# Prompt local attention: the multiplication by the inverse sums on ScalarE, the turn after three eighths of a tile

## What was changed

The four multiplications of a unit's exponentials by the inverse sums move from VectorE (`dve_probs`) to ScalarE (`act_probs`). VectorE keeps the sum and the reciprocal (`dve_inverse`) and signals them with the counter that also signals the maxima, now `max_inverse`. The turn is placed before chunk 3 instead of chunk 4. ScalarE's order within a tile becomes: multiplications of the last unit, copy of its turned probabilities, exponentials of the next unit. VectorE's becomes: reciprocal, mask and maxima of the next unit, output of the last unit.

```diff
--- before.py
+++ after.py
@@ -1072,20 +1072,24 @@
         self.pt = k.small("swa_pt", [P, 2, 4, P])
         self.mx, self.m, self.nm, self.d, self.den, self.es, self.r = (
             [k.small(f"swa_{n}{i}", [P, 4]) for i in range(2)] for n in ("mx", "m", "nm", "d", "den", "es", "r"))
-        (self.scores, self.masked, self.max_ready, self.exps, self.probs, self.turned, self.pt_ready, self.pv,
-         self.pv_free) = (k.counter(f"swa_{n}") for n in ("scores", "masked", "max", "exps", "probs", "turned", "pt",
+        (self.scores, self.masked, self.max_inverse, self.exps, self.probs, self.turned, self.pt_ready, self.pv,
+         self.pv_free) = (k.counter(f"swa_{n}") for n in ("scores", "masked", "max_inverse", "exps", "probs", "turned", "pt",
                                                          "pv", "pv_free"))
 
     def unit(self, tiles, u):
 
         t, units = self.first + u, 2 * NBLK
         if u:
-            follow(tiles, t - 1, lambda dve, n: self.dve_probs(dve, u - 1), lambda act, n: self.act_turned(act, u - 1))
-            inside(tiles, t, 4, lambda pe: self.pe_turn(pe, u - 1))
+            follow(tiles, t - 1, lambda dve, n: self.dve_inverse(dve, u - 1), lambda act, n: self.act_probs(act, u - 1))
+            inside(tiles, t, 3, lambda pe: self.pe_turn(pe, u - 1))
             inside(tiles, t, 7, lambda pe: self.pe_values(pe, u - 1))
         if u < units:
             inside(tiles, t, 0, lambda pe: self.pe_scores(pe, u))
-            follow(tiles, t - 1, lambda dve, n: self.dve_max(dve, u), lambda act, n: self.act_exps(act, u))
+            follow(tiles, t - 1, lambda dve, n: self.dve_max(dve, u))
+        if u:
+            follow(tiles, t - 1, None, lambda act, n: self.act_turned(act, u - 1))
+        if u < units:
+            follow(tiles, t - 1, None, lambda act, n: self.act_exps(act, u))
         if u:
             follow(tiles, t - 1, lambda dve, n: self.dve_out(dve, u - 1))
 
@@ -1147,15 +1151,19 @@
         k.dve_link(dve.tensor_reduce(self.mx[i][:, :], self.s[i][:, :, :], AX.X, ALU.max))
         k.dve_link(dve.scalar_tensor_tensor(head(self.m), head(self.mx), 0.125, sink, ALU.mult, ALU.max))
         dve.tensor_tensor(head(self.d), sink, head(self.m), ALU.subtract)
-        dve.tensor_scalar(self.nm[i][:, :], self.m[i][:, :], -1.0, None, ALU.mult).then_inc(self.max_ready.s, 1)
-
-    def dve_probs(self, dve, u):
-        k, s, r = self.k, self.s[u % 2][:, :, :], self.r[u % 2][:, :]
+        dve.tensor_scalar(self.nm[i][:, :], self.m[i][:, :], -1.0, None, ALU.mult).then_inc(self.max_inverse.s, 1)
+
+    def dve_inverse(self, dve, u):
+        k, r = self.k, self.r[u % 2][:, :]
         dve.wait_ge(self.exps.s, u + 1)
         k.dve_link(dve.tensor_tensor(r, self.den[u % 2][:, :], self.es[u % 2][:, :], ALU.add))
-        k.dve_link(dve.reciprocal(r, r))
+        dve.reciprocal(r, r).then_inc(self.max_inverse.s, 1)
+
+    def act_probs(self, act, u):
+        s = self.s[u % 2]
+        act.wait_ge(self.max_inverse.s, 2 * u + 2)
         for h in range(4):
-            ins = dve.tensor_scalar(s[:, h, :], s[:, h, :], r[:, h:h + 1], None, ALU.mult)
+            ins = act.activation(s[:, h, :], s[:, h, :], ACT.Copy, scale=self.r[u % 2][:, h:h + 1])
         ins.then_inc(self.probs.s, 1)
 
     def dve_out(self, dve, u):
@@ -1166,7 +1174,7 @@
 
     def act_exps(self, act, u):
         i = u % 2
-        act.wait_ge(self.max_ready.s, u + 1)
+        act.wait_ge(self.max_inverse.s, 2 * u + 1)
         for h in range(4):
             act.activation(self.s[i][:, h, :], self.s[i][:, h, :], ACT.Exp, scale=0.125, bias=self.nm[i][:, h:h + 1],
                            accum_out=self.den[i][:, h:h + 1])
```

## What the kernel has to compute

```python
def sink_probs(scores, valid, sink):
    s = jnp.where(valid, scores, NEG)
    m = jnp.maximum(jnp.max(s, axis=-1, keepdims=True), sink)
    p = jnp.exp(s - m)
    return p / (jnp.sum(p, axis=-1, keepdims=True) + jnp.exp(sink - m))

def swa_prompt(q, k, v, sinks):
    ...
    scores = jnp.einsum('bnqkgd,bnskd->bnkgqs', qb, kk) * (SW_HEAD_DIM ** -0.5)
    ...
    p = sink_probs(scores, valid, sink)
    o = jnp.einsum('bnkgqs,bnskd->bnqkgd', p, vv)
    return o.reshape(bsz, seq, SW_HEADS * SW_HEAD_DIM)
```

## The kernel as it stood

| what | value |
|---|---|
| time, median of 3 runs | 1888.58 us (1886.63 to 1896.49) |
| profiled execution, its own time | 1893.18 us |
| profiled execution, span | 1891.4 us |
| TensorE matmul busy | 1731.5 us (92% of the span) |
| VectorE busy | 823.9 us (44%) |
| ScalarE busy | 621.2 us (33%) |
| GpSimd busy | 590.7 us (31%) |
| mean granted TensorE clock | 0.939 |
| first and last start of the VectorE multiplication (L1158) | 101.0 and 173.5 us |

### Its profile

One profiled execution on the slowest core, in us unless ns is written; L12 is line 12 of the kernel. 1 busy time (PEld: TensorE's weight loads), 2 busy tenths in 40 slices (PEclk: granted clock), 3 DMA queues, 4 the chain that ended last, 5 costly groups with the idle time before them and its releaser, 6 DMA issues. The chain is left out here.

```text
span 1891.4 us, 31488 instructions
## 1 busy us (share of the span) xinstructions
PE 1731.5 (92%) x13521; PEld 1631.4 (86%) x13521; DVE 823.9 (44%) x1251; ACT 621.2 (33%) x1071; POOL 590.7 (31%) x268
## 2 busy tenths in 40 slices
PE   6999888997999999999999997766998899999998
PEld 5988557995999999999998887554997899999998
DVE  4776275534522111135974433658564622121211
ACT  3344203542433222232422221235444433132312
POOL 1322001530444444443432221001442244444442
PEclk9999577998999999999999889768998999999999
DMA  4221122453433333332322211354354233333332
GB/s 118 70 79 46 42 24 65 119 169 110 117 91 100 90 90 90 96 95 71 97 75 62 56 45 38 89 141 110 95 184 134 61 97 90 91 98 91 90 90 90
DMA packets 294588, 170.64 MB, mean 90 GB/s; under 512 B 18863, under 2 KB 281183, under 8 KB 294298
## 3 DMA queue, kind: packets, MB, share of 16 engines
q1 hardware_dynamic: 253016, 123.85, 23.7%
q10 hardware_dynamic: 41434, 44.79, 7.9%
HBM read 155.91 MB, written 13.84 MB: 90 GB/s over the span
## 5 line engine op out<-in xcount | busy, mean ns | idle before, releaser
L464 POOL TENSOR_TENSOR w_lo<-w_raw,w_hi 128x1024 fp32r<-128x1024 f32 (+2 forms) x264 | 590.5, 2237 | 1283.6 <-ACT w_hi L453 1283.5
L453 ACT ACTIVATE w_hi<-w_raw 128x1024 fp32r<-128x1024 f32 (+2 forms) x264 | 254.5, 964 | 865.4 <-PE banks L392 808.2
L392 PE MATMUL banks<-xn_hi,w_hi 128*128 128x264 f32 (+2 forms) x1920 | 487.6, 291 | 2.8 <-DVE x L667 2.0
L392 PE MATMUL banks<-xn_lo,w_hi 128*128 128x264 f32 (+2 forms) x1920 | 477.9, 285 | 0.0
L392 PEld LDWEIGHTS banks<-xn_hi,w_hi 128*128 128x128 f32 (+1 forms) x1920 | 365.5, 190 | 9.6 <-issue 5.5
L392 PEld LDWEIGHTS banks<-xn_lo,w_hi 128*128 128x128 f32 (+1 forms) x1920 | 365.5, 190 | 1.4
L392 PE MATMUL banks<-xn_hi,w_lo 128*128 128x264 f32 (+2 forms) x1920 | 269.3, 285 | 2.4 <-POOL w_lo L464 2.4
L392 PEld LDWEIGHTS banks<-xn_hi,w_lo 128*128 128x128 f32 (+1 forms) x1920 | 242.7, 188 | 8.4 <-issue 3.8
L392 PE MATMUL banks<-hid_hi,w_hi 128*128 128x256 f32 (+1 forms) x1024 | 249.3, 284 | 0.0
L392 PE MATMUL banks<-hid_lo,w_hi 128*128 128x256 f32 (+1 forms) x1024 | 249.1, 283 | 0.0
L516 DVE TENSOR_TENSOR x<-banks,x 128x520 f32<-128x520 f32 x104 | 72.5, 697 | 341.3 <-PE banks L392 341.3
(11 more groups left out here) (490 smaller groups left out, 2431.6 us busy)
## 6 DMA issues: line engine op xcount, KB each, us to landing
w_raw<-in_ffn_w SPq DMA_DIRECT2D x128, 512.0 KB, 4.0
w_raw<-in_odd_w_in SPq DMA_DIRECT2D x36, 512.0 KB, 3.8
kc<-in_cache_mem_k ACTq DMA_DIRECT2D x16, 512.0 KB, 8.4
vc<-in_cache_mem_v ACTq DMA_DIRECT2D x16, 512.0 KB, 7.4
w_raw<-in_even_w_in SPq DMA_DIRECT2D x14, 512.0 KB, 3.8
w_raw<-in_odd_w_out SPq DMA_DIRECT2D x24, 256.0 KB, 2.8
w_raw<-in_mem_wk SPq DMA_DIRECT2D x8, 512.0 KB, 3.8
w_raw<-in_mem_wq SPq DMA_DIRECT2D x8, 512.0 KB, 4.0
```

What stands on the lines that cost most here:

```text
L392: last = pe.matmul(out, (lo if part == "lo_hi" else hi)[:, kk, 0:m], (rl if part == "hi_lo" else rh)[:, row, c0:c1], start=kk == 0 and par ...
L453: act.activation(k.w_hi[n % RING][:, 0:t["nk"], 0:t["m"]], k.w_raw[n % RING][:, 0:t["nk"], 0:t["m"]], ACT.Copy).then_inc(k.w_hi_ready.s, 1)
L464: pool.tensor_tensor(k.w_lo[n % RING][:, view[0], view[1]], k.w_raw[n % RING][:, view[0], view[1]], k.w_hi[n % RING][:, view[0], view[1]]. ...
```

## Expected

The prediction took TensorE to bound the kernel where the change acts, other engines costing time only where it waits. Six waits 3.4, first unit 1.3 and clock chance 0.4 sum to 5.1 us of 1888.6: 1883.5 us, range 1879.0 to 1888.5.

## On the chip

The edit hardly moved the run time (-0.31%).

| | before | after |
|---|---|---|
| median | 1888.92 us (20 runs) | 1883.59 us (20 runs) |
| lowest to highest | 1884.95 to 1896.49 | 1879.06 to 1888.67 |
| profiled span | 1891.4 us | 1884.5 us |
| mean granted clock | 0.939 | 0.941 |
| VectorE busy | 823.9 us | 801.5 us |

The kernel is faster: the ratio is 0.9969 with a 95% interval of 0.9959 to 0.9979 (4.0 to 7.7 us), 5.3 us by the medians.

What follows compares the result with a forecast made beforehand.

Steps and rivals of the forecast that it cites:

- The probabilities are ready before the turn, and the waits of the ordinary tiles go: Stretch from 60 to 260 us: ScalarE has the probabilities at 133.3, TensorE comes at 133.5; six waits go, 3.4 us.
- ScalarE needs 0.5 us for each multiplication, 2.0 us for four: Ordinary tile: ScalarE, free from 131.22, does the four multiplications at an exponential's price and ends at 133.3.
- The first unit gains 1.3 us: First unit: it waits for the exponentials first and keeps a wait, but its multiplication shortens by 3.3 - 2.0 = 1.3 us.
- The turn can stand after 18 matmuls instead of 24, because the probabilities are there by then: Ordinary tile: TensorE comes to the earlier turn at 133.5 instead of about 134.25 and need not wait.
- The clock's fall behind the first unit's wait probably stays: After the first unit's wait: half-cut wait probably leaves the clock at 0.50 from 105 to 107 us; 0.4 us counted.
- The longer ScalarE work and the earlier maxima fit in: Within the tile: VectorE's maximum chain moves earlier, and ScalarE's 2.0 us more fit into its idle time.
- its strongest danger: At the earlier turn: probabilities late behind ScalarE's weight split, about 0.8 us in each of eight units, second clock drop, 1895 us.
- The sum: Whole kernel: 3.4 + 1.3 + 0.4 = 5.1 us of 1888.6, so 1883.5 us.
- The forecast's two terms of waits: TensorE's waits for the multiplication: 3.4 us for the six that go, 1.3 us for the first unit's shorter multiplication.
- the term of the later units: Units after the first: their six waits for VectorE's multiplication go, 3.4 us.

## Review

### Why the time came out as predicted, and which step failed

**The main cause.** The stretch spoken of here runs from the scores of the first attention unit to the first matmul of the next stage; the turn is the transposition of a unit's probabilities on TensorE, and an ordinary tile is the time from one turn to the next. In this stretch TensorE sets the pace, and in 7 of 8 units it waited at the turn for probabilities that VectorE was late with. VectorE was late because GpSimd held it: the four multiplications of 128x256 took 3.32 us beside GpSimd's subtraction. With the subtraction started after them, nothing else changed, they took 1.15 us and the kernel 1879.39 us against 1889.13. On ScalarE they took 1.71 us beside the same subtraction, and the ordinary tile went from 9.81 to 9.15 us. With the move to ScalarE alone, the turn left at a half of the tile, the kernel took 1882.37 us against 1889.13; with both changes it took 1883.59 us against 1888.92.

How the hold looks, in the first and in the third unit of the kernel before:

```profile
100.99 3.26 DVE L1158 TENSOR_SCALAR swa_s<-swa_s,swa_r 128x256 f32<-128x256 f32 x4
101.50 2.34 POOL L464 TENSOR_TENSOR w_lo<-w_raw,w_hi 128x1024 fp32r<-128x1024 f32 x1 [8.72 <-ACT w_hi L453]
...
122.14 1.14 DVE L1158 TENSOR_SCALAR swa_s<-swa_s,swa_r 128x256 f32<-128x256 f32 x4
123.28 2.40 POOL L464 TENSOR_TENSOR w_lo<-w_raw,w_hi 128x1024 fp32r<-128x1024 f32 x1 [8.56 <-ACT w_hi L453]
...
124.93 1.03 PE L1121 MATMUL banks<-const,swa_s 128*128 128x128 f32 x8
```

In the first unit VectorE started ahead of GpSimd, and the four, which are separate instructions, took 3.26 us all the same: the first two took 0.35 us each, and the third, which began at 101.52, just behind GpSimd's start, took 2.47 us and ended at 103.99, after GpSimd's end at 103.84. In the third unit GpSimd happened to start only when the four were done; they took 1.14 us, and this is the one turn of the kernel before that had no wait. So the hold goes with the overlap inside one and the same kernel too.

Not every VectorE operation is held: in the changed kernel the mask (1.23 us, which reads the matmul banks) and the maxima (1.22 us) ran beside GpSimd at nearly their usual 1.21 and 1.22 us. The Trainium skill, "SBUF — State Buffer", section "SBUF: two separate sides", says that VectorE and GpSimd have one port pair in common, an exclusive lock, and that "the other fully blocks"; it holds for a VectorE operation in a 2-port mode or with two SBUF inputs, and ScalarE's ports are its own. By that rule the move to ScalarE pays, and the traces agree: 3.32 us with GpSimd, 1.15 without, 1.71 on ScalarE. Which mode the multiplication ran in no run here shows.

**Point by point.**

- *The probabilities are ready before the turn, and the waits of the ordinary tiles go* (3.4 us forecast). Right, but the term was too small. The waits of the ordinary tiles are gone, and 0.37 us is left at the last turn. From the first to the last turn the kernel before took 69.59 us and the changed one 65.38, 4.21 us less; with the move alone, the turn left at its old place, it was 64.87, 4.72 us less. The forecast added the idle time of the matmuls, 0.43 us in an ordinary tile, but the tile became 0.66 us shorter. The weight loads, which run ahead of the matmuls, show it: they waited 0.64 us there, and 8.0 us in the seven waits together, against 6.6 us of the matmuls (us in total, times, longest us):

```profile
PEld banks L1121 <- DVE swa_s L1158: 8.0, 7, 3.4
```

- *ScalarE needs 0.5 us for each multiplication, 2.0 us for four.* Too high: 1.71 us measured. One takes 0.49 us, but each began 0.40 us behind the one before, ahead of its end. (From a start at 131.22 the forecast's 2.0 us lead to 133.2 and not to the 133.3 that it wrote; nothing hangs on that.)
- *The first unit gains 1.3 us.* The size came out, its turn came 1.24 us earlier in the stretch, but by two errors that cancel. The multiplications became 1.57 us shorter there (3.26 to 1.69) and not 1.3, and they started 0.33 us later in the stretch, at 101.26, as ScalarE first worked on its weight split (100.31 to 101.35).
- *The turn can stand after 18 matmuls instead of 24, because the probabilities are there by then.* The step that failed: the forecast took the earlier place as free and had no term for it. In the ordinary tiles it was free, as no turn waited there; in the first and the last unit the turn still waited. 6 matmuls that ran ahead of the turn now run behind it, so behind the last turn the stretch lasted 23.14 us instead of 22.39, 0.75 us given back, and the last turn waited 0.37 us where with the old place it waited for nothing. With the earlier place alone, the multiplication still on VectorE, the ordinary tile grew by 0.73 us and the kernel took 1894.78 us against 1889.13. With the move to ScalarE and the old place the stretch took 93.39 us, with both 94.66: the place cost 1.27 us, read from one profile of each and not clear of noise in the timed runs.
- *The clock's fall behind the first unit's wait probably stays* (0.4 us for the chance that it goes). It stayed: 0.50 from 105 to 107 us in both, at a price of 1.6 us in both. The first wait was 3.18 us before and 2.66 after; with the old place of the turn it was 1.95, and the clock fell all the same. With GpSimd's subtraction started later and nothing moved it was 1.06 us, and the clock stayed at 1.00.
- *The longer ScalarE work and the earlier maxima fit in.* Right: from 60 to 260 us the list of TensorE's waits has none for the maxima or the exponentials. The waits of about 0.8 us behind ScalarE's weight split that the forecast named as its strongest danger did not come in the ordinary tiles; there the four ended at 131.71, 0.35 us ahead of the turn.
- *The sum.* The stretch became 4.70 us shorter: 1.24 ahead of the first turn and 4.21 between the turns, less 0.75 behind the last. The forecast's two terms of waits were 4.7 together. That they agree is luck in part, as two errors cancel: the term of the later units was 1.3 us too small (3.4 against the 4.72 of the move alone), and 1.27 us of the place were left out, 0.5 of them at the last turn and 0.75 behind it. The whole was forecast as 5.1 us, with 0.4 for a clock that did not recover, and is 5.3 by the medians, with an interval of 4.0 to 7.7; the 0.6 us by which this exceeds the stretch are within that noise.

**The rest.** The profiled pair differs by 6.9 us, 2.2 more than the stretch. It arose later and where the clock changes level: from 240 to 260 us it was 0.97 before and 0.86 after, from 320 to 360 us 0.92 and 1.00. The first output tile behind the attention came 3.1 us earlier (304.6 to 301.5), the first of the feed-forward 7.2 us earlier (506.2 to 499.0). The same program spreads over 9.6 us in the 20 timed runs, so a difference of 2 us between two single profiles is not laid to the change. Nor do the stretch and the whole time agree closely in the other variants: 8.06 us longer in the stretch and 5.6 us by the medians with the earlier place alone, 5.97 and 6.8 us shorter with the move alone, 8.37 and 9.7 us shorter with GpSimd's subtraction started later. The direction is the same each time; what the later stages add or take stays open.

### What to carry to other kernels

Before work is moved off a slow engine, look at what runs beside its slow operation: here four operations took 3.3 us beside another engine and 1.15 us without it. Starting that other engine about 1.3 us later gained 9.7 us, and the move alone 6.8 us; the delayed result was there at 139.33, 0.9 us ahead of the first matmul that needs it (140.24). The intervals of these two gains overlap, but the stretch was 2.4 us shorter in the profile with the late start, where the clock did not fall. Where one engine works in order and waits for a result that arrives a fixed time after the start of a tile, a place ahead of the result costs its distance (0.73 us for 6 matmuls here), since the work that could cover the wait then stands behind it. For the gain of a removed wait, compare the time from one turn to the next, not the idle time of the matmuls alone.

### What the runs showed of the hardware

- A short wait of TensorE can cost its clock. Behind first waits of 1.95, 2.66, 3.18 and 3.89 us, in four of the kernels, the granted clock fell to 0.50 (1.2 GHz) and the next tile took 1.6 us longer; behind 1.06 us, in the fifth, it stayed at 1.00 (2.4 GHz). At the last turn, a wait of 1.25 us left it at 1.00 (the kernel before), and one of 1.97 us took it to a mean of 0.68 over 5 us (the earlier place alone).
- A small VectorE operation is held too. This row of the changed kernel's timeline, usually 0.16 us, lasted until GpSimd's subtraction (from 101.43, 2.35 us) had ended; the maxima just ahead of it (from 102.03, 1.22 us) ran beside the same subtraction at their usual length:

```profile
103.28 0.52 DVE L1152 SCALAR_TENSOR_TENSOR swa_m<-swa_mx,sink_row 128x4 f32<-128x4 f32 x1
```
